# Up projection on the unnormalised residual, with the norm factors applied by token to its results, and weight rings of seven units

## The diff under test

The rings hold seven units: the raw copies and the halves of the four new slots lie in the areas of the keys and the latents, which are free by then, and high and low parts are made up to six and five units ahead. The up projection reads halves of `xs * g_ffn` without the norm factor. The sum of squares is taken with the squares as the stationary operand, so that it comes out by token in three columns; its root and three Newton steps give a factor by token, which times the identity (`diag`) and through a product with ones becomes `row_factor`, a row copied to all partitions. VectorE multiplies each up result in PSUM by it before the convolution (`scale_up`). The residual products stand behind the second and the fourth up unit. The last three down units come together at the end, the `gH`/`gL` buffers are three deep, and four `w_o` units, not three, are begun before the last heads are there.

```diff
-NRAW, NHL = 3, 3
+NRAW, NHL, RING = 3, 3, 7
+HIGHS_AHEAD, LOWS_AHEAD, NPOOLED = 6, 5, 4
 UNIT_QI, UNIT_U, UNIT_Q, UNIT_O, UNIT_FF = 0, 4, 8, 12, 20
 
-FFN_UNITS = [(i, part) for i in range(NF + 1) for part in (0, 1, 2) if (i < NF if part < 2 else i > 0)]
-FFN_UNITS = [(i - 1, 2) if part == 2 else (i, part) for i, part in FFN_UNITS]
+FFN_UNITS = [u for i in range(NF) for u in [(i, 0), (i, 1)] + [(i - 1, 2)] * (1 <= i < NF - 2)]
+FFN_UNITS += [(i, 2) for i in range(NF - 3, NF)]
 NUNITS = UNIT_FF + len(FFN_UNITS)
...
-        kiH, kiL = sb("kiH", [P, SEQ], F32R), sb("kiL", [P, SEQ], F32R)
-        cTH, cTL = sb("cTH", [P, SEQ], F32R), sb("cTL", [P, SEQ], F32R)
-        cH, cL = sb("cH", [P, NT, CL], F32R), sb("cL", [P, NT, CL], F32R)
+        (kiH, kiL), (rawK,) = area("ki_area", 2 * SEQ, [("kiH", [P, SEQ], F32R), ("kiL", [P, SEQ], F32R)],
+                                   [("rawK", [P, 4, KT, P], F32)])
+        (cTH, cTL), (wT,) = area("ct_area", 2 * SEQ, [("cTH", [P, SEQ], F32R), ("cTL", [P, SEQ], F32R)],
+                                 [("wT", [P, 2, 2, KT, P], F32R)])
+        (cH, cL), (wC,) = area("c_area", 2 * SEQ, [("cH", [P, NT, CL], F32R), ("cL", [P, NT, CL], F32R)],
+                               [("wC", [P, 2, 2, KT, P], F32R)])
...
         def has_raw(u):
 
-            return w_loaded[u % NRAW], 16 * (u // NRAW + 1)
+            return w_loaded[slot(u)], 16 * sum(slot(v) == slot(u) for v in range(u + 1))
 
         def ffn_unit(i, part):
             return UNIT_FF + FFN_UNITS.index((i, part))
 
+        def slot(u):
+
+            return u % NRAW if u < UNIT_O else (u - UNIT_O) % RING
+
+        def in_raw_before(u):
+
+            return u - NRAW if NRAW <= u < UNIT_O + NRAW else u - RING if u >= UNIT_O + RING else None
+
+        def in_halves_before(u):
+            return u - RING if u >= UNIT_O + RING else None
+
         def raw(u):
-            return wraw[:, u % NRAW]
+            return wraw[:, slot(u)] if slot(u) < NRAW else rawK[:, slot(u) - NRAW]
+
+        def halves_of(u):
+            k = slot(u)
+            return (wH[:, k], wL[:, k]) if k < NHL else ((wT, wT, wC, wC)[k - NHL][:, (k - NHL) % 2, 0],
+                                                         (wT, wT, wC, wC)[k - NHL][:, (k - NHL) % 2, 1])
 
         def part_hi(u):
-            return wH[:, u % NHL]
+            return halves_of(u)[0]
 
         def part_lo(u):
-            return wL[:, u % NHL]
+            return halves_of(u)[1]
...
-            (15, 1): [("halo_norm_high",)], (15, 2): [("halo_norm_low",)], (15, 3): [("halo_out",)]})
+            (15, 1): [("halo_norm_high",), ("highs", UNIT_O + 5)], (15, 2): [("halo_norm_low",)], (15, 3): [("halo_out",)]})
...
-                            ("project_heads",), ("out", end)]
+                            ("highs", UNIT_O + 6), ("project_heads",), ("out", end)]
...
+                old = in_raw_before(u)
+                if old is not None and old < UNIT_O:
+                    sp.wait_ge(unit_done, old + 1)
+                elif old is not None:
+                    sp.wait_ge(*low_of(old))
+                    sp.wait_ge(*has_high(old))
+                sp.dma_start(raw(u), unit_source(u)).then_inc(w_loaded[slot(u)], 16)
                 if u == UNIT_U + NHL - 1:
 
                     sp.wait_ge(lg_free, len(INDEX))
                     sp.wait_ge(ih_free, 1)
                     sp.dma_start(invc[:], a["inv_count"].unsqueeze(0).to_broadcast([P, 4, 2, SEG])).then_inc(invc_loaded, 16)
-                if u == UNIT_FF - 1:
+                if u == UNIT_FF + 3:
...
             def project_pooled():
                 pe.wait_ge(ttr_done, lq.n)
-                for m in range(NHL):
+                for m in range(NPOOLED):
+                    if m == 3:
+                        pe.wait_ge(hw_lo, 1)
                     project(m, range(4, KT))
 
             def project_heads():
                 pe.wait_ge(hw_lo, 1)
-                for m in range(NHL):
+                for m in range(NPOOLED):
                     project(m, range(0, 2))
 
             do = {"logits": logits, "turn": turn, "value": value, "sums": sums, "out": out_heads, "halo_logits": halo_logits,
@@ -866,38 +891,42 @@
             pe.wait_ge(ttr_done, lq.n)
 
 
-            def square_sum(m, ready, src, bank):
-                pe.wait_ge(ready, m + 1)
-                T.matmul(bank, ones[:], src, start=(m == 0), stop=(m == KT - 1)).then_inc(ss_used, 1)
+            def square_sums(m):
+                pe.wait_ge(sq_ready, m + 1)
+                for j, first in enumerate((0, P, NS - P)):
+                    src = sqn[:, m % 2].rearrange("p s n -> p (s n)")[:, first:first + P]
+                    ins = T.matmul(ps[:, 5, j:j + 1], src, ones[:, 0:1], start=(m == 0 and j == 0), stop=(m == KT - 1),
+                                   skip_group_check=True)
+                ins.then_inc(ss_used, 1)
 
             for m in range(KT):
-                project(m, (2, 3) if m < NHL else (4, 5, 6, 7, 0, 1, 2, 3), last=True)
+                project(m, (2, 3) if m < NPOOLED else (4, 5, 6, 7, 0, 1, 2, 3), last=True)
                 if m:
-                    square_sum(m - 1, sq_ready, sqn[:, (m - 1) % 2].rearrange("p s n -> p (s n)"), ps[:, 5, 0:NS])
+                    square_sums(m - 1)
 
             def residual(m, s):
-                pe.wait_ge(x1_ready, m + 1)
                 T.matmul(down(s, m // 4)[:, (m % 4) * P:(m % 4 + 1) * P], xs[:, m, s, CONV_HALO:], ident[:], start=(m % 4 == 0),
                          stop=False, skip_group_check=True)
 
-            for m in range(2):
-                for s in range(2):
-                    residual(m, s)
-            square_sum(KT - 1, sq_ready, sqn[:, (KT - 1) % 2].rearrange("p s n -> p (s n)"), ps[:, 5, 0:NS])
-            for m in range(2, 4):
-                for s in range(2):
-                    residual(m, s)
-            for m in range(4, KT):
-                residual(m, 1)
-            pe.wait_ge(vn_ready, 2)
-            for m in range(4, KT):
-                residual(m, 0)
-
+            def residual_second():
+
+                for m in range(KT):
+                    residual(m, 1)
+
+            def residual_first():
+
+                pe.wait_ge(row_copied, 1)
+                for m in range(KT):
+                    residual(m, 0)
+
+            def rows_of_factors():
+                pe.wait_ge(diag_ready, 1)
+                T.matmul(ps[:, 5, 0:NS], ones[:], diag[:], start=True, stop=True).then_inc(rows_ready, 1)
 
             def down_products(i):
                 wh, wl = next_unit()
                 pe.wait_ge(g_lo, i + 1)
-                b = i % 2
+                b = i % 3
...
+                        if n == 0 and k == 4:
+                            square_sums(KT - 1)
+                        if n == 1 and k == 4:
+                            rows_of_factors()
                     ins.then_inc(unit_done, 1)
-                if i:
+                if i == 0:
+                    residual_second()
+                if i == 1:
+                    residual_first()
+                if 1 <= i < NF - 2:
                     down_products(i - 1)
-            down_products(NF - 1)
+            for i in range(NF - 3, NF):
+                down_products(i)
...
             def used_unit(u):
 
                 act.wait_ge(unit_done, u + 1)
                 if u >= UNIT_O:
-                    weight_highs(u + 1 + NHL)
+                    weight_highs(u + 1 + HIGHS_AHEAD)
...
+            A.activation(st[:, 31:32], ones[:, 0:1], ACT.Sqrt)
             for m in range(KT):
-                used_unit(UNIT_O + m)
+                if m < KT - 1:
+                    used_unit(UNIT_O + m)
                 act.wait_ge(x1_ready, m + 1)
+                A.activation(h2H[:, m].rearrange("p (s n) -> p s n", s=2), xs[:, m], ACT.Copy, scale=gf[:, m:m + 1]).then_inc(h_hi, 1)
                 if m >= 2:
                     act.wait_ge(ss_used, m - 1)
                 A.activation(sqn[:, m % 2], xs[:, m], ACT.Square).then_inc(sq_ready, 1)
-            root(ffn_norm, NS)
-            for k in range(KT):
-                act.wait_ge(hf_ready, KT + k + 1)
-                A.activation(h2H[:, k], sqq[:, k, 0:NS], ACT.Copy).then_inc(h_hi, 1)
+            act.wait_ge(vn_ready, n_sqrt.up())
+            A.activation(x1_root, x1_var, ACT.Sqrt).then_inc(sn_ready, 1)
+            A.activation(st[:, 31:32], ones[:, 0:1], ACT.Tanh)
+            used_unit(UNIT_O + KT - 1)
+            act.wait_ge(rows_ready, 1)
+            A.activation(row_factor[:], ps[:, 5, 0:NS], ACT.Copy).then_inc(row_copied, 1)
 
             def conv_input(i, half):
                 n, c = 2 * i + half, i + half * NF
                 used_unit(ffn_unit(i, half))
+                act.wait_ge(up_scaled, n + 1)
...
-                if i >= 2:
-                    act.wait_ge(unit_done, ffn_unit(i - 2, 2) + 1)
```

(106 more changed lines are left out.)

## The computation

```python
D_MODEL, SEQ, D_FF, CONV_WIDTH, EPS = 1024, 2048, 2816, 3, 1e-6   # float32 throughout

def rmsnorm(x, g):
    y = x * lax.rsqrt(jnp.mean(x * x, axis=-1, keepdims=True) + EPS)
    return y * g

def conv_glu_ffn(h, w_up, conv_w, conv_b, w_down):
    a = h @ w_up                                        # (S, 2 * D_FF)
    ap = jnp.pad(a, ((0, 0), (CONV_WIDTH - 1, 0), (0, 0)))
    conv = conv_b + sum(ap[:, j:j + S] * conv_w[j] for j in range(CONV_WIDTH))
    gate, up = jnp.split(conv, 2, axis=-1)
    return (jax.nn.silu(gate) * up) @ w_down

# per layer, a_out: attention heads (512 wide), b_out: pooled features (512 wide)
x = x + concat([a_out, b_out], -1) @ w_o
x = x + conv_glu_ffn(rmsnorm(x, g_ffn), w_up, conv_w, conv_b, w_down)
y = rmsnorm(x, g_final)
```

## Baseline

| | |
|---|---|
| time, median of 2 runs | 631.99 us (630.14 to 633.84) |
| the profiled execution's own time | 633.18 us |
| its span on the slowest core (core 1) | 631.1 us; the others 623.5 to 627.3 us |
| busy on that core: TensorE, VectorE, ScalarE, GpSimd | 540.5, 448.0, 325.2, 103.4 us |
| mean granted TensorE clock of the cores | 0.954 to 0.961 |
| DMA | 59.85 MB, mean 95 GB/s |

### One profiled run, no edit

The page is one execution under the profiler, slowest core; times in us unless marked ns, Lnnn a source line. Parts: engine busy times, 40 slices in busy tenths (PEclk is TensorE's granted clock), DMA queues, the critical chain, the costliest instruction groups (busy, mean ns, idle before and its releaser), DMA issues.

```text
span 631.1 us, 9942 instructions; the slowest of 8 cores (623.5 to 631.1 us)
## 1 busy us (share of the span) xinstructions
PE 540.5 (86%) x3723; PEld 470.1 (75%) x3723; DVE 448.0 (71%) x1007; ACT 325.2 (52%) x589; POOL 103.4 (16%) x69
## 2 busy tenths in 40 slices
PE   3897998778859765799899997977999999999993
PEld 3887885466547543677678886976999998999992
DVE  3699689988988998798867744127666657666665
ACT  2555438764334557365446552434555545555554
POOL 1000000003500123004000000730333223333210
PEclk9998999999989995799999999888999999999998
DMA  8971030112011000002000000551566566665551
GB/s 251 300 260 45 10 125 1 27 41 68 34 35 68 34 1 1 0 2 70 32 1 2 2 1 1 104 172 53 174 180 190 175 187 199 182 183 185 173 161 66
DMA packets 18335, 59.85 MB, mean 95 GB/s; under 512 B 2800, under 2 KB 3696, under 8 KB 18160
## 3 DMA queue, kind: packets, MB, share of 16 engines
q1 hardware_dynamic: 18288, 59.22, 30.5%
HBM read 58.17 MB, written 1.05 MB: 94 GB/s over the span
## 4 chain that ended last, share of the span: by engine, by line
PE 54%; DVE 29%; ACT 6%; DMA 5%; issue 4%; SPq 1%; POOL 0%; DVEq 0%; ACTq 0%
PE ps L531 8%; PE ps L533 8%; PE ps L532 8%; DVE junk L1448 5%; PE ps L704 4%; PE ps L797 3%; PE ps L906 3%; PE ps L907 3%; PE ps L908 3%; DMA wraw<-in_w_up 3%; PE ps L814 2%; PE ps L815 2%; DMA xq<-in_xq 2%; PE ps L621 2%; DVE cnt L1459 2%
## 5 line engine op out<-in xcount | busy, mean ns | idle before, releaser
L482 POOL TENSOR_TENSOR wL<-wraw,wH 128x1024 fp32r<-128x1024 f32 x30 | 73.6, 2460 | 292.3 <-ACT wH L942 236.0
L531 PE MATMUL ps<-h2H,wL 128*128 128x260 f32 x352 | 100.5, 285 | 3.9 <-DVE h2L L1745 3.9
L533 PE MATMUL ps<-h2H,wH 128*128 128x260 f32 x352 | 100.1, 284 | 0.0
L532 PE MATMUL ps<-h2L,wH 128*128 128x260 f32 x352 | 99.8, 284 | 0.0
L942 ACT ACTIVATE wH<-wraw 128x1024 fp32r<-128x1024 f32 x74 | 75.8, 1051 | 43.5 <-PE ps L533 33.4
L531 PEld LDWEIGHTS ps<-h2H,wL 128*128 128x128 f32 x352 | 66.5, 189 | 5.9 <-issue 4.0
L532 PEld LDWEIGHTS ps<-h2L,wH 128*128 128x128 f32 x352 | 66.7, 189 | 0.7
L533 PEld LDWEIGHTS ps<-h2H,wH 128*128 128x128 f32 x352 | 66.8, 190 | 0.0
L563 PE MATMUL ps<-wckR,xraw 128*128 128x192 f32 x256 | 48.7, 348 | 17.1 <-DVE wckR L1289 10.0
L704 PEld LDWEIGHTS ps<-junk,identB 128*128 128x128 bf16 x544 | 32.3, 101 | 41.3 <-DVE junk L1448 40.2
L1268 DVE TENSOR_TENSOR wL<-wraw,wH 128x1024 fp32r<-128x1024 f32 x44 | 53.9, 1225 | 10.5 <-ACT wH L942 10.5
(11 more groups left out here) (328 smaller groups left out, 1279.1 us busy)
## 6 DMA issues: line engine op xcount, KB each, us to landing
wraw<-in_w_up SPq DMA_DIRECT2D x44, 512.0 KB, 4.6
wraw<-in_w_down SPq DMA_DIRECT2D x22, 512.0 KB, 3.8
xraw<-in_x_keys SPq DMA_DIRECT2D x16, 512.0 KB, 8.7
wraw<-in_w_in SPq DMA_DIRECT2D x12, 512.0 KB, 3.2
wraw<-in_w_o SPq DMA_DIRECT2D x8, 512.0 KB, 3.2
xq<-in_xq SPq DMA_DIRECT2D x1, 1168.0 KB, 14.7
y<-yo SPq DMA_DIRECT2D x4, 256.0 KB, 2.1
wckR<-in_w_ck SPq DMA_DIRECT2D x1, 768.0 KB, 7.2
```

Of the source, the lines that this page charges most:

```text
L482: G_.tensor_tensor(part_lo(u), raw(u), f(part_hi(u)), ALU.subtract).then_inc(w_lo_pool, 1)
L531: T.matmul(out, aL, bH, start=start, stop=False)
L532: T.matmul(out, aH, bL, start=False, stop=False)
L533: return T.matmul(out, aH, bH, start=False, stop=stop)
```

## Measured

Slower: a run takes 1.5% more time than it did.

The changed kernel took 641.87 us (median of 11 runs, 640.53 to 654.31) against 632.44 us for the kernel before on the same chips: ratio 1.0153, 95% interval 1.0131 to 1.0175. It is slower by about 9 us.

The account below looks back on a forecast made before the run. It took a pause between two dense TensorE stretches, then TensorE, as the limit: 18.8 us saved, 3.9, 0.5 and 1.5 given back, 1 and 1.5 gained, 15 to 16 us off. Forecast 616 us, 609 to 624.

Parts of the forecast that it names:

- 13.9 forecast: Stretch before the feed-forward rounds: 18.8 us saved, 1 gained on square sums, less 3.9, 0.5 and 1.5 us given back.
- a sum of busy time: Feed-forward rounds: scaling adds 14 VectorE operations to 64, at 0.61 us each; 47 of 59.5 us busy, so TensorE stays limit.
- The rival it named: Late factor, scaling before each convolution holds accumulator banks; TensorE waits about 1 us in 22 rounds, 638 us; slower: chance 0.06.
- removing the norm from the start of the up projection: Between attention and up projection: about 18.8 of the 38.7 us go.
- The pause: Between two dense TensorE stretches, from 396 us to the first wait-free up product at 434.7 us: 38.7 us.
- the sum had 17.3: Path from 396 us on: 138 products of output units at 0.125 us, 17.3 us.
- The eight square sums: Before the up projection: narrower square sums, 5.7 us of records before, gain 1 us.
- The attention's end: Two high parts and a fourth projected unit put inside it give back 1.5 us.
- Three down units at the end: End of the feed-forward part: three down units instead of a wait for the gate gain 1.5 us.
- the residual products: 3.9 us of TensorE that lay in the pause, now between up units, given back.
- the row product: Broadcast of the norm factors before the scaling: 0.5 us given back.
- loads were no limit: Ring of seven, filled during the attention, takes the 9.12 us weight load off the chain before the up projection.

## Looking back

### Why the prediction was wrong

The forecast was 616 us, 609 to 624, some 16 us faster; the kernel became about 9 us slower (641.87 against 632.44 us). On the slowest cores' timelines 15 us of the miss lie in the feed-forward rounds with their last products (13.6 us lost, 1.5 us of gain forecast), and 9 us in the stretch before them (4.7 us gained, 13.9 forecast).

**Main cause, shown: the round of the feed-forward part became VectorE's, 9.28 us, where TensorE needs 8.5 us.** Two things had to meet. The scaling puts two operations of 0.43 us into VectorE's in-order round, and ScalarE's 0.57 us behind each, for which VectorE then waits 0.63 us. And with lows (the low parts of weight units) made five units ahead, one of VectorE's two lows begins while GpSimd makes its own, and lasts 2.48 us in place of 1.22 us, ending 1.08 us after GpSimd. Without these 1.26 us VectorE's round would be 8.02 us, below TensorE's. Each of the two by itself leaves the rounds of the changed kernel at TensorE's pace, as the time from the first down product to the last shows:

| kernel | first to last down product, us | time, us (ratio to before) |
|---|---|---|
| before | 178.2 | 632.44 |
| changed | 191.8 | 641.87 (1.0153) |
| changed, scaling taken out (a low of 2.67 us stayed) | 176.4 | 628.3 (0.9927) |
| changed, GpSimd making only 8 of each 128 columns of its low parts (all lows of VectorE 1.22 us) | 177.6 | 628.3 (0.9930) |
| changed, lows three units ahead and not five, nothing left out | 180.9 | 631.46 (0.9966) |

In the last of these the two lows no longer overlapped. Of the 13.6 us lost in the changed kernel, 9.0 us are the added waits for the gated low halves (10.2 us against 1.2 us); the last twelve products, part of them at half clock, took 4.6 us for 3.0, another 1.6 us, and 3.0 us are not assigned.

The scaling is no free addition in the old rings either: put alone into the kernel before, it took that to 641.93 us (some 8 us by the ratio), with rounds of 8.6 us and lows of 1.22 us. There the way was another one: a ring of load, two high copies and GpSimd's low of 8.63 us, a last wait of 4.0 us, and twelve last products at half clock, together some 7.5 us. So the scaling costs time there without any overlap of the lows, but by a round of 8.6 us; the round of 9.28 us needs the overlap, which came with the new lead.

This case's trace agrees with the Trainium skill, "SBUF — State Buffer", section "Who interferes with whom": a VectorE instruction with two inputs in SBUF contends with a GpSimd instruction that reads SBUF, and the one that starts second is held until the first is done. Here VectorE's low began 1.00 us into GpSimd's 2.40 us and ended at GpSimd's end plus 1.08 us; with GpSimd's work shrunk to 128x64 the length was 1.217 us.

**The step that failed.** The prediction held VectorE against TensorE by a sum of busy time: 47 of 59.5 us with the scaling, "so TensorE stays the limit". The busy time came out as said (47.25 of 60 us), but by luck, and the conclusion did not hold. The forecast put 0.61 us on each of 14 added operations, which took 0.43 us; the measured 47.25 us hold 1.26 us of waiting for GpSimd in each round, and with the overlap gone VectorE was busy for 42.80 of 60 us. A round in order is its busy time plus its waits inside: two for ScalarE of 0.63 us, one for the gated high half of 0.48 us; and one operation's length was not its length alone. Busy at 79% was already the limit.

**The rival it named** was close in its number, 638 us, and half right in its way: the scaling in series before the convolution, about 1 us in each of 22 rounds. It named banks held by a late factor; TensorE in fact waited for VectorE's gated low halves (`gL`), and the factor was not late. It lacked the overlap with GpSimd, without which the rounds are at TensorE's pace.

**The head.** That removing the norm from the start of the up projection brings the rounds forward was right, but by 4.7 us to the first down product on the slowest core (1.9 us by the median of the cores) and not by 13.9 (the forecast's sum without its gain at the end). The pause was also read from the core on which it was longest: 36.0 us from the first output product to the first up product, where the other seven had 31.2 to 33.5. In the changed kernel's slowest core this stretch took 25.8 us, where the sum had 17.3:

- The eight square sums were taken as a gain of 1 us and otherwise left out. They stand between the products; seven of them, before the first up product, took 5.8 us on the chain (0.56 us each at full clock, 1.07 to 1.44 at half). They were narrower but not shorter: the kernel before took 0.44 us for each at full clock (its core 6). The products alone are 120 at 0.12 us, 14.4 us, as a unit was begun earlier.
- The remaining 5.6 us are mostly the half clock (the lower of TensorE's two levels, 1.2 of 2.4 GHz): TensorE ran at 0.50 to 0.64 of its clock from 398 to 411 us on seven of eight cores, behind waits of 1.4 and 1.75 us, and there a product took 0.22 us and not 0.12. A wait of 0.6 us for the first squares is in them too. The core that had 1.00 from 398 us on (core 0, with 0.69 from 394 to 398 us) took 21.9 us for the same stretch, not 25.8; it began it 4.5 us earlier as well, and had the shortest span, 631.3 us. The sum took full clock for granted although the clock before was 0.86 in that stretch. What makes the clock fall was not found: that core had the same two waits, and with 22 added products in the waits three cores of eight kept it full.
- The attention's end came 3.4 us later (397.71 against 394.34 us, on two different cores; the medians of the cores are 397.4 and 393.5), not 1.5 us. Taking back what was put there made that part 3 us earlier and the kernel no faster (644.23 us): the same high copies then held up ScalarE's squares, for which TensorE waited 3.4 us.

**The end.** Three down units at the end were to gain 1.5 us. With the scaling taken out TensorE had no wait there, and the rounds took 176.4 us against 178.2 before, so the gain is there when VectorE keeps up. With the scaling TensorE waited 3.0 us for the last gated half (1.2 us before). Some of the last products then ran at 0.43 us where they take 0.23 at full clock. With the lead set to three the wait was 2.4 us still, and the products behind it were slow too.

**What held:** the residual products took 3.6 us (twice 1.78) where 3.9 were forecast, the row product 0.44 us for 0.5, no product waited for the factor, and loads were no limit. With the rounds back at TensorE's pace the kernel was 4 to 5 us faster than before with work left out, and 2 us with all of it: most of the rest of the forecast gain was missing in the head.

### What to carry to other kernels

For an engine that works in order, add up one period of its chain, the waits for other engines inside it too, and hold that against the period of the limiting engine; a busy share of 79% can be the limit. When the lead or the order of work on VectorE and GpSimd changes, look in the trace at whether their two-input operations in SBUF now overlap, since one then waits for the other's end: here a lead of three units in place of five was worth 10 to 12 us. Work lifted off a critical wait leaves what stood in that stretch besides (small products, half clock), and that has to be in the sum. Read a pause from several cores before pricing it: on the slowest core it was 36.0 us, on the others 31.2 to 33.5.

### What the runs showed of the hardware

A product with one column is not small: a group of three fp32 products of 128x128 by 128x1 took 0.56 us on TensorE's chain at full clock, as much as 4.7 fp32r products of 260 columns at 0.12 us, and more than the one fp32 product of 260 columns that it replaced (0.44 us). A 128x1024 subtraction on VectorE took 1.22 us alone and up to 2.69 us when GpSimd's began before it. TensorE's last products took 0.23 us each behind a wait of 1.2 us and 0.43 us behind waits of 2.4, 3.0 and 4.0 us. The cores of one execution, on the same instructions, differed in the clock that they were granted: from 398 to 411 us core 0 of the changed kernel had 1.00 and cores 3 and 6 had 0.51, behind the same waits of 1.4 and 1.75 us, and what decides it stays open.
